# Head sums of four tiles side by side on TensorE, their inverse roots and exchanged halves copied from GpSimd's queue

**Profile.** How to read it: one execution, slowest core, us unless ns; L and a number is a source line. 1 busy time by engine, 2 the same in 40 slices (tenths; PEclk the granted TensorE clock), 3 DMA queues, 4 the chain that set the end, 5 groups by cost and what they waited for, 6 DMA issues and landing times.

```text
span 3039.8 us, 33448 instructions
## 1 busy us (share of the span) xinstructions
PE 2926.5 (96%) x13265; PEld 1464.3 (48%) x13265; DVE 1115.6 (37%) x1678; ACT 622.8 (20%) x1157; POOL 78.3 (3%) x92
## 2 busy tenths in 40 slices
PE   7999999999999999999999999999979998999999
PEld 4565655555555222222234655677433333334547
DVE  4764546566614000000147554334121110138352
ACT  3145530000002110101022453111011101021161
POOL 1000000000000001102000000000000000000000
PEclk9999999999999999999999999999989999999999
DMA  8230013443523899999971201223489999974300
GB/s 256 66 94 15 15 38 129 174 165 125 165 78 111 355 374 396 368 401 349 364 208 38 80 28 30 74 83 90 180 337 417 418 418 418 418 227 114 83 1 28
DMA packets 252321, 587.50 MB, mean 193 GB/s; under 512 B 64280, under 2 KB 143912, under 8 KB 231048
## 3 DMA queue, kind: packets, MB, share of 16 engines
q1 hardware_dynamic: 237072, 554.02, 49.4%
q0 software_dynamic: 7680, 22.62, 2.5%
q10 hardware_dynamic: 7416, 8.71, 1.2%
HBM read 561.44 MB, written 15.21 MB: 190 GB/s over the span
## 4 chain that ended last, share of the span: by engine, by line
PE 87%; DMA 7%; DVE 3%; issue 1%; ACT 1%; SPq 1%; ACTq 0%; DVEq 0%; POOL 0%; POOLq 0%
PE ps L1076 26%; PE ps L1527 10%; PE ps L1651 7%; PE ps L1539 5%; PE ps L1141 5%; PE ps L1096 5%; PE ps L1191 5%; PE ps L1367 3%; PE ps L1355 3%; PE ps L1401 3%; PE ps L1204 2%; PE ps L1588 2%; PE ps L1165 2%; DMA ring<-in_w_e_up 1%; DMA ring<-in_w_e_down 1%; PE ps L1341 1%
## 5 line engine op out<-in xcount | busy, mean ns | idle before, releaser
L1076 PE MATMUL ps<-hT,ring 128*128 128x512 f32 (+1 forms) x1696 | 604.5, 514 | 3.5 <-ACT hT L1889 3.4
L1076 PEld LDWEIGHTS ps<-hT,ring 128*128 128x128 f32 x1696 | 321.9, 191 | 276.0 <-issue 251.9
L1527 PE MATMUL ps<-ring,hT 128*64 128x512 f32 x992 | 235.9, 605 | 3.0 <-DMA ring<-in_w_e_up 3.0
L1141 PE MATMUL ps<-hT,ring 128*128 128x512 f32 (+1 forms) x448 | 181.5, 533 | 0.7 <-DVEq L1874 0.7
L1651 PE MATMUL ps<-ring,hT 128*64 128x512 f32 x640 | 157.6, 602 | 17.4 <-DMA ring<-in_w_e_down 10.0
L1889 ACT ACTIVATE prob<-prob,nms 128x768 f32<-128x768 f32 (+5 forms) x224 | 159.2, 711 | 14.9 <-DVE nms L2582 4.5
L1191 PE MATMUL ps<-merged,ring 128*128 128x512 f32 (+1 forms) x384 | 142.7, 526 | 3.1 <-issue 3.1
L1367 PE MATMUL ps<-con,prob 128*128 128x128 f32 x872 | 140.1, 283 | 3.5 <-DVE merged L2606 1.6
L1076 PE MATMUL ps<-obuf,ring 128*128 128x512 f32 (+1 forms) x384 | 142.1, 523 | 0.0
L1367 PEld LDWEIGHTS ps<-con,prob 128*128 128x128 f32 x872 | 96.4, 140 | 91.8 <-issue 78.8
L1889 ACT ACTIVATE prob<-ps 128x768 f32<-128x768 f32 (+2 forms) x55 | 36.7, 667 | 490.7 <-PE ps L1076 418.9
(11 more groups left out here) (368 smaller groups left out, 3675.1 us busy)
## 6 DMA issues: line engine op xcount, KB each, us to landing
ring<-in_w_e_gate SPq DMA_DIRECT2D x79, 1024.0 KB, 15.4
ring<-in_w_e_up SPq DMA_DIRECT2D x65, 1024.0 KB, 14.4
ring<-in_w_e_down SPq DMA_DIRECT2D x60, 1024.0 KB, 13.5
ring<-in_w_in SPq DMA_DIRECT2D x49, 1024.0 KB, 6.1
ring<-in_w_ada SPq DMA_DIRECT2D x48, 1024.0 KB, 6.7
merged<-in_w_e_up SPq DMA_DIRECT2D x25, 1024.0 KB, 14.8
merged<-in_w_e_down SPq DMA_DIRECT2D x19, 1024.0 KB, 12.6
merged<-in_w_e_gate SPq DMA_DIRECT2D x18, 1024.0 KB, 16.0
```

The source lines that it names most:

```text
L1076: mm = pe.matmul(ps[:, b + a:b + e], lhs[:, k, :], rhs[:, k, a:e], start=k == 0, stop=k == nk - 1)
L1141: mm = pe.matmul(ps[:, BANK[SIDE]:BANK[SIDE] + hi - lo], ring3(slot)[:, k, m % 2 * P:(m % 2 + 1) * P], h3[:, k, lo:hi], start=k == 0, stop ...
L1527: mm = pe.matmul(ps[e * CX:(e + 1) * CX, b + h * 512:b + (h + 1) * 512], lhs, second_weights(slot_of[sub], e, h), start=k == 0, stop=k == ...
```

**Timings so far.**

| what | before |
| --- | --- |
| time, median of 3 runs | 3042.7 us (3042.65 to 3042.92) |
| the profiled execution: time, span | 3041.93 us, 3039.8 us |
| TensorE busy, mean granted clock | 2926.5 us (96%), 0.994 |
| VectorE, ScalarE, GpSimd busy | 1115.6, 622.8, 78.3 us |
| TensorE in the chain that ended last | 87% |
| head-sum matmuls in the trace | 66 of 512 columns, 24 of 256 (each float32 matmul is two records) |
| reciprocal of a root: 768, 512 columns | 4.95 us x12, 3.35 us x21 |
| norm of a tile: 768, 512 columns | 1.02, 0.76 us |
| first score group (S) on TensorE, its two row maxima on VectorE | 1.56 us, 0.96 us each |
| the four exchange copies of a tile | 64 KB each, 2.4 us to issue all four on ScalarE's queue, median 2.0 to 2.1 us from issue to landing |

**Reference program.**

```python
def rmsnorm(x, g):
    x32 = x.astype(jnp.float32)
    y = x32 * lax.rsqrt(jnp.mean(x32 * x32, axis=-1, keepdims=True) + EPS)
    return (y * g.astype(jnp.float32)).astype(x.dtype)

def apply_rope(x, cos, sin):
    half = HEAD_DIM // 2
    ...
    x1, x2 = x[..., :half], x[..., half:]
    return jnp.concatenate([x1 * c - x2 * s, x2 * c + x1 * s], axis=-1)

def q_heads(p_q, qg, n_heads, n_kv, rope):
    B, n, _ = p_q.shape
    q = rmsnorm(p_q.reshape(B, n, n_heads, HEAD_DIM), qg)
    if rope is not None:
        q = apply_rope(q, *rope)
    return q.reshape(B, n, n_kv, n_heads // n_kv, HEAD_DIM)

def kv_heads(p_kv, kg_a, kg_b, rope):
    ka, va, kb, vb = jnp.split(p_kv, [KV_A, 2 * KV_A, 2 * KV_A + KV_B], axis=-1)
    ka = rmsnorm(ka.reshape(B, n, N_KV_A, HEAD_DIM), kg_a)
    kb = rmsnorm(kb.reshape(B, n, N_KV_B, HEAD_DIM), kg_b)
    ...
```

**Modification.** Head sums are made for four tiles together, a quad. The weight is now 32 columns of the ones matrix (16 for each head), and tile r of the quad writes partitions 32r to 32r + 31 of one PSUM slot; so one root and one inversion serve up to four tiles. As each sum then lies on 16 partitions, GpSimd's queue copies one partition of each head to the 64 partitions of that head (job `spread`, two copies for each tile). After the norms of the quad (job `nrm`, one for each tile) the same queue exchanges the halves (`swap`), tiles of one kind together, and the rotations follow. Squares have four buffers, spread roots and exchanged halves have places for four tiles. Ten tiles are quads of 4, 4 and 2, and thirteen are quads of 4, 4, 4 and 1. In layers 0 and 1 the stages left of the second quad are all placed before the first value product, the sums, spread, norms and exchange of the last quad right after it, and its two rotations after the second score group.

```diff
@@ -160,10 +160,11 @@
         cond = pr[0:2 * KD, 2, 0:P]
-        roots = [rs, pr[:, 1, :]]
-        squares = [sq, pr[:, 2, :]]
-        turn_terms = [[b.rearrange("p (c f) -> p c f", c=2) for b in (pr[:, 0, 0:NX], merged[:, 4 * NT:4 * NT + NX])]] * 2
-        turn_terms.append([pr[:, 0, 0:NX].rearrange("p (c f) -> p c f", c=2), pr[:, 0:2, NX:NT]])
+        roots = [rs, sq]
+        squares = [pr[:, r, :] for r in range(4)]
+        by_tile = merged[:].rearrange("p (r t) -> p r t", t=NT)
+        inverse_roots = [by_tile[:, 0:4, :]] * 2 + [obuf[:, 0:4 * NX].rearrange("p (r t) -> p r t", t=NX)]
+        turn_terms = [by_tile[:, 4:8, 0:NX]] * 2 + [obuf[:, 4 * NX:8 * NX].rearrange("p (r t) -> p r t", t=NX)]
         rsn = pr[:, 3, 0:NX]
@@ -364,24 +365,31 @@
 
-            order, sums, rots, swaps = [], [], [], []
+            tiles = [j[1:] for j in jobs if j[0] == "qk"]
+            order, waiting, made = [], [], 0
             for j in jobs:
                 order.append(j)
-                if swaps:
-                    order.append(("swap",) + swaps.pop(0))
-                while len(rots) > 1:
-                    order.append(rots.pop(0))
-                if sums:
-                    t = sums.pop(0)
-                    order.append(("hs",) + t)
-                    rots.append(("rot",) + t)
-                    swaps.append(t)
-                if j[0] == "qk":
-                    sums.append(j[1:])
-            order += [("swap",) + t for t in swaps] + rots
-            for t in sums:
-                order += [("hs",) + t, ("swap",) + t, ("rot",) + t]
-            return order
+                for stages in waiting:
+                    order += stages.pop(0)
+                waiting = [stages for stages in waiting if stages]
+                if j[0] != "qk":
+                    continue
+                made += 1
+                if made % 4 == 0 or made == len(tiles):
+                    n = (made - 1) // 4
+                    quad = tiles[4 * n:made]
+                    sums = [("hs", l, n), ("spread", l, n)]
+                    normed = [("nrm",) + t for t in quad] + [("swap", l, n)]
+                    rots = [("rot",) + t for t in quad]
+                    if made == len(tiles) and l < 2:
+                        for stages in waiting:
+                            order += sum(stages, [])
+                        waiting = [[sums + normed]]
+                        late = rots
+                    else:
+                        waiting.append([sums, normed, rots])
+            assert not waiting
+            return order + late if l < 2 else order
 
@@ -463,9 +471,10 @@
                 first.insert(1, ("nc", l))
-            attention, last = attention_order(l), first.pop()
-            assert last == last_rot(l, 1)
-            attention.insert(attention.index(("S", l, 1)) + 1, last)
+            attention, first, last = attention_order(l), first[:-2], first[-2:]
+            assert last[1] == last_rot(l, 1)
+            at = attention.index(("S", l, 1)) + 1
+            attention[at:at] = last
             return first + attention + with_modulation(l, dense) + (tail_first, tail_second)[l]()
@@ -512,11 +521,35 @@
         qsq_ready = event("head_square_ready", of("qk"))
-        qn_ready = event("head_normed", of("hs"))
+        inverted = event("head_roots_inverted", of("hs"))
+        qn_ready = event("head_normed", of("nrm"))
         q_ready = event("head_rotated", of("rot"))
-        s_swapped = [sem(f"head_halves_swapped{n}") for n in range(2)]
-        rots = of("rot")
-        rot_number = {j[1:]: n for n, j in enumerate(rots)}
+        s_spread = sem("head_roots_spread")
+        s_swapped = sem("head_halves_swapped")
+        quads, quad_of, place_of = {}, {}, {}
+        for n in range(3):
+            tiles = [j[1:] for j in PLAN[n] if j[0] == "qk"]
+            for at, t in enumerate(tiles):
+                quad_of[t], place_of[t] = ("hs", n, at // 4), at % 4
+                quads.setdefault(("hs", n, at // 4), []).append(t)
+
+        def kinds(quad):
+
+            out = []
+            for r, t in enumerate(quads[quad]):
+                if out and t[1][:-1] == quads[quad][r - 1][1][:-1] and t[1][-1].isdigit():
+                    out[-1][1] = r + 1
+                else:
+                    out.append([r, r + 1])
+            return out
+
+        swap_at, spread_at, before_quad = {}, {}, {}
+        swaps, spreads, quad_before = 0, 0, None
+        for j in of("hs"):
+            before_quad[j], quad_before = quad_before, j
+            swaps += len(kinds(j)) * P // (HD // 2) * 16
+            spreads += len(quads[j]) * 2 * 16
+            swap_at[j], spread_at[j] = swaps, spreads
         v_ready = event("values_ready", of("v"))
@@ -936,6 +969,11 @@
 
+        def summed(quad):
+
+            wide = [r for r, t in enumerate(quads[quad]) if width(*t) == NT]
+            return [(slice(0, 32 * len(quads[quad])), 0, NX)] + ([(slice(32 * wide[0], 32 * (wide[-1] + 1)), NX, NT)] if wide else [])
+
         def halves(w):
@@ -1198,6 +1246,8 @@
                     n, nt = (P, 6) if l < 2 else (P, 4) if j[2] == 0 else (CH, 4)
+                    if j == ("v", 2, 0):
+                        need(h_ready, (2, "mix", KD - 1, 0))
                     b = begin(j)
@@ -1335,13 +1385,15 @@
                         pe.wait_ge(s_const, 16)
-                    need(qsq_ready, ("qk",) + j[1:])
+                    need(qsq_ready, ("qk",) + quads[j][-1])
                     b = begin(j, HEAD_SUMS)
-                    for a, e in halves(width(*j[1:])):
-                        mm = pe.matmul(ps[:, b + a:b + e], con[:, C_HEAD:C_HEAD + P], squares[hs_number[j] % 2][:, a:e],
-                                       start=True, stop=True)
+                    for a, e in halves(NT):
+                        for r, t in enumerate(quads[j]):
+                            if width(*t) >= e:
+                                mm = pe.matmul(ps[32 * r:32 * (r + 1), b + a:b + e], con[:, C_HEAD + HD - 16:C_HEAD + HD + 16],
+                                               squares[r][:, a:e], start=True, stop=True, tile_position=(0, 32 * r))
                     part(mm, j)
-                elif kind in ("swap", "rot"):
+                elif kind in ("spread", "nrm", "swap", "rot"):
                     pass
@@ -1800,16 +1852,40 @@
 
+            def spread_and_swap(quad):
+
+                l = quad[1]
+                pool.wait_ge(inverted.sem, inverted.at[quad])
+                col = NT if hs_number[quad] % 2 == 0 else 0
+                for r, t in enumerate(quads[quad]):
+                    w = width(*t)
+                    for h in range(2):
+                        root_row = bass.AP(sqrs, (32 * r + 16 * h) * 2 * NT + col, [[2 * NT, 1], [0, HD], [1, w]])
+                        pool.dma_start(inverse_roots[l][h * HD:(h + 1) * HD, r, 0:w], root_row).then_inc(s_spread, 16)
+                pool.wait_ge(qn_ready.sem, qn_ready.at[("nrm",) + quads[quad][-1]])
+                if before_quad[quad]:
+                    pool.wait_ge(q_ready.sem, q_ready.at[("rot",) + quads[before_quad[quad]][-1]])
+                for a, e in kinds(quad):
+                    tiles = tiles_from(*quads[quad][a], e - a)
+                    for r in range(0, P, HD // 2):
+                        to, at = slice(r, r + HD // 2), r + HD // 2 if r % HD == 0 else r - HD // 2
+                        pool.dma_start(turn_terms[l][to, a:e, :], tiles[at:at + HD // 2]).then_inc(s_swapped, 16)
+
             load_params(pool, 1)
             pool.memset(clear, 0.0).then_inc(s_clear, 1)
             pool.dma_start(wr[:, :, :], w_router[0].rearrange("(k p) e -> p k e", p=P)).then_inc(s_router, 16)
             pool.wait_ge(s_clear, 1)
+            spread_and_swap(hs_of[0][0])
             pool.wait_ge(q_ready.sem, q_ready.at["rot", 0, "ka"])
             for t in range(NT // P):
                 st, r = ("x", t * P) if t < NX // P else ("c", t * P - NX)
                 pool.dma_start(sums[st][r:r + P, :], clear).then_inc(s_zeroed, 16)
+            for quad in hs_of[0][1:]:
+                spread_and_swap(quad)
             for l in range(DEPTH):
                 if l == 1:
+                    for quad in hs_of[1]:
+                        spread_and_swap(quad)
                     pool.wait_ge(oT_ready.sem, oT_ready.at["O", 1, 2 * TILES[1] - 1])
@@ -1842,6 +1918,8 @@
                         fetch_rows(1, i, (0, 1))
+            for quad in hs_of[2]:
+                spread_and_swap(quad)
 
@@ -1963,31 +2041,30 @@
                     w = width(l, j[2])
-                    n = hs_number[("hs",) + j[1:]]
+                    n = hs_number[quad_of[j[1:]]]
                     b = A.read(j)
-                    if n >= 2:
-                        A.read(hs_of[l][n - 2])
+                    if n >= 1:
+                        A.read(hs_of[l][n - 1])
                     elif l > 0:
                         A.read(("affT", l - 1, "x"))
```

(65 more changed lines are left out.)

**Outcome.** Change in run time: +5.5%.

The changed kernel takes 3209.9 us (3209.2 to 3212.2) against 3042.7 us (3040.9 to 3042.9) for the kernel before: the ratio is 1.055, 95% interval 1.0538 to 1.0563. It is 167 us slower, and the forecast was 3042 us with 3028 to 3056 as its range.

What follows compares the result with a forecast made beforehand. TensorE was taken to set the time where the change acts. Head sums save 22 us and a wait 2 us, longer serial chains add 23 us, near nothing in sum: 3042 us, range 3028 to 3056.

Steps and rivals of the forecast that it cites:

- The size of the spread: Layer 0, before the first scores: some 8 us for a full quad's eight transfers, 6 us for the half quad's.
- this danger: Spreads re-reading a row for 64 partitions, beside weight loads: 3 to 4 us more per transfer, 3056 us; slower overall 0.29.
- the quads of layer 2 cost nothing: Layer 2: its quads end behind six products, so they add no time.
- The gain forecast on TensorE: Head sums on TensorE: 33.5 us go, ten groups of four tiles leave 11.7 us, so 22 us are saved.
- The series ahead of the first scores: Serial quad stages before first scores: 49 against 36 us of TensorE work in layer 0, 41 against 31 in layer 1.
- The second quad's exchange of halves: Layer 0, the swap between norms and rotations in the series before the first scores: 8 us.
- the sum: Whole kernel: -22 us head sums, -2 us wait at the last block's start, +23 us waits before scores, near nothing.

**Why the prediction was wrong.**

The main cause of the measured outcome: each spread copy (it copies a head's inverse roots from where they lie to the 64 partitions of that head) reads one SBUF partition 64 times, such copies land slowly, and TensorE runs out of work before they have landed. The eight copies of the first 768-column quad (1.57 MB) needed 32.0 us from first issue to last landing, 49 GB/s. With only the source partitions changed, to the 16 that hold the same sums, the kernel fell from 3209.9 to 3074.1 us, and the copies of the second quad landed 10.7 us after their first issue in place of 33.3. That is 136 of the 167 us. (The kernel that reads 16 partitions is called the one with the fast source below.)

- **The size of the spread was the step that failed.** The prediction took 8 us for a full quad and 6 for a half: 0.53 us for GpSimd to issue each copy, and about 3 us to land. It measured 32.0 and 21.0 us. The nearest copies that had been measured, the exchanges of 64 KB that land in 2 us, read 32 different partitions once each. No row of the kernel before showed a copy that reads one partition for many others, so the price came from a different access pattern. The prediction named this danger, but priced it at 3 to 4 us for each of four transfers, 3056 us in all.
- **That the quads of layer 2 cost nothing failed with it.** The stretch from layer 1's last scores to layer 2's first grew by 35 us. VectorE waited for each spread in its fixed order and could not copy finished products out of PSUM, and the projections and value products then waited for it: 41.2 and 19.7 us over all layers, where the prediction had no wait at all.
- **The queue was not the reason.** Begun from ScalarE's hardware queue the same copies needed 34.6 us and the kernel 3220.1 us. The Trainium skill, "SBUF — State Buffer", section "SBUF: two separate sides", warns that some VectorE operations lock GpSimd out, which then can't write the descriptors of a copy begun from its queue, and that a copy from ScalarE's queue escapes that. The run does not show that lock at work here, since the other queue brought nothing.
- **Four neighbouring partitions are not enough, 16 are.** With four neighbours in place of one row the kernel took 3213.8 us, no gain, with 16 it took 3074.1 us, and with 64, which hold other data, 3071.4 us. The Trainium skill, "SBUF — State Buffer", section "Door 1: The DMA port swizzle", says that a group of four neighbouring partitions, and the group 32 above it, lie behind one port for DMA, and the next four behind another. By that the eight rows read (0, 16, 32, 48, 64, 80, 96 and 112) lie behind four ports, and their four-row groups behind the same four. The step between 4 and 16 agrees with it. A plain rate per port does not: by it the four copies of the half quad, whose rows lie behind two ports, would take as long as the eight copies of a full quad, whose rows lie behind four, and they took 21.0 against 32.0 us. So a shared port is a likely reason and not a shown one, the more so as the copies of four neighbours also began on the DMA engines in another way (a share of 0.26 in the first 2 us, against 1.60).
- **The gain forecast on TensorE came.** The head sums of a full quad took 1.47 us where one tile had taken 1.29, and all of them together 12.3 us of TensorE's time, against 11.7 forecast and 33.5 before: 21 us less. VectorE fell by 90 us, 1115.6 to 1025.9, which bought nothing that shows: before, VectorE had kept TensorE waiting for 6.4 us in all at the scores, the projections and the value products.
- **The series ahead of the first scores was right in kind and too small in size.** Forecast were waits of 13 us in layer 0 and 10 us in layer 1. With the fast source they were 19.4 and 15.1 us, the waits at the first two score groups (query times key) taken together. The spread of the last pair took 8.2 us in layer 0, not 6, beside weight loads, and that of the second quad 10.7 us, not 8. The second quad's exchange of halves, also forecast at 8 us, took 8.3 us there, but 13.8 us in the changed kernel, where it ran beside weight loads, 273 GB/s in all. With the fast source and the last pair's sums, roots, spread, norms, exchange and rotations left out the waits at the second score group fell from 17.4 and 12.0 us to 1.5 us each, and the time from 3074.1 to 3037.3 us.
- **The clock was no term of the sum.** In the 30 us in which TensorE stood before layer 0's second score group the granted clock fell to 0.50, the 1.2 GHz level, and the group then took 2.93 us in place of 1.56. TensorE was busy 4.7 us longer than before in as many matmul records, though the head sums had become 21 us shorter: an estimate of 26 us for slower matmuls. In the kernel with the fast source the same reckoning gives 11 us (2916.4 busy). It shrinks with the waits and is best read as their consequence.

The accounts close. The waits of TensorE on VectorE at the scores, the projections and the value products rose by some 165 us (171.9 against 6.4), slower matmuls add 26, and the head sums take 21 off: 170, where the span of the profiled execution grew by 168.8. Two things stay open: why half as many copies need two thirds of the time, and whether the 3.6 to 3.8 us can be saved that TensorE waits at the first score group for the second quad's last rotation, even without the last pair. Neither was tried.

**What to carry to other kernels.**

Price a copy by its access pattern, not by its bytes: if the source is one partition and the destination 64, look for a row with such a copy, or expect several times the time of a plain one. A sum that already lies on 16 equal partitions should be spread from all 16. When stages of several tiles are gathered into one, the serial chain grows to the sum of their latencies; compare it with the work TensorE has in hand before the first consumer, and keep the last, half-filled group from standing ahead of that consumer in an engine's fixed order. The runs show what that group cost here, 37 us with the fast source; no run has put it in another place.

**What the runs showed of the hardware.**

DMA engines can be counted as busy for 98% to 107% of a stretch and move only 32 to 41 GB/s, as they did in the changed kernel's first spread. With 16 source partitions in place of one they moved 201 GB/s at a share of 0.96, here in the kernel with the fast source (start to end, length, busy us of TensorE, its weight loads, VectorE, ScalarE and GpSimd with their instructions, granted clock, DMA share, GB/s):

```profile
151.00:155.00 4.00, 4.00 (x38) 4.00 (x37) 0.96 (x1) 0.00 (x0) 0.25 (x1) 1.00 0.96 201
```

Over the whole spread of a quad the share was 0.78 in the changed kernel and 0.73 with the fast source, and the same 1.57 MB took 32.0 and 10.7 us. A high DMA share with few GB/s was thus the mark of copies that were held up at their source. Copies of this kind also occupy ScalarE's hardware queue: eight took 25.8 us to issue, where four exchange copies took 2.4 us. And four 32-column matmuls of 512 float32 columns ran side by side at nearly the price of one: a quad's sums took 1.47 us at 768 columns.
